# A four-layer decoder trunk: the layer-to-layer transpose by DMA instead of by TensorE

**Trace summary.** The page is one execution under the profiler, slowest core; times in us unless marked ns, Lnnn a source line. Parts: engine busy times, 40 slices in busy tenths (PEclk is TensorE's granted clock), DMA queues, the critical chain, the costliest instruction groups (busy, mean ns, idle before and its releaser), DMA issues.

```text
span 2757.7 us, 46855 instructions; the slowest of 8 cores (2751.7 to 2757.7 us)
## 1 busy us (share of the span) xinstructions
PE 2684.1 (97%) x14680; PEld 1419.0 (51%) x14680; DVE 1815.7 (66%) x2361; ACT 1450.6 (53%) x2083; POOL 502.2 (18%) x918
## 2 busy tenths in 40 slices
PE   4999999999999999999999999999999999999997
PEld 1444456665444445666544444666654444466664
DVE  2884488843888358883488736887358863788636
ACT  3663286632777237772376615766237751467522
POOL 2221122211122112221112211222102211122110
PEclk9999999999999999999999999999999999999999
DMA  9645574454854556444484546645458545754443
GB/s 180 107 70 81 92 169 66 66 83 68 212 82 75 76 119 133 68 74 73 94 198 72 77 73 142 115 66 85 66 116 167 78 70 77 175 85 65 72 70 107
DMA packets 128986, 273.27 MB, mean 99 GB/s; under 512 B 13936, under 2 KB 19056, under 8 KB 128240
## 3 DMA queue, kind: packets, MB, share of 16 engines
q0 software_dynamic: 107296, 191.18, 46.0%
q1 hardware_dynamic: 21456, 79.10, 8.8%
HBM read 424.03 MB, written 37.32 MB: 167 GB/s over the span
## 4 chain that ended last, share of the span: by engine, by line
PE 89%; DVE 6%; issue 3%; DMA 1%; ACT 1%; DVEq 0%; POOL 0%; ACTq 0%; POOLq 0%
PE ps L261 84%; DVE XV L709 3%; DVE XV L700 2%; PE ps L268 2%; PE ps L346 2%; DMA identb<-ident 1%; ACT junk L500 0%; DVE lnS L697 0%; PE ps L279 0%; DVE XV L718 0%; ACT XT L411 0%; DVE lnS L713 0%; PE ps L270 0%; DVE XC L546 0%; POOL wring L732 0%
## 5 line engine op out<-in xcount | busy, mean ns | idle before, releaser
L261 PE MATMUL ps<-xb,wring 128*128 128x384 bf16 (+1 forms) x10240 | 1927.4, 348 | 38.9 <-DMA identb<-ident 38.9
L261 PEld LDWEIGHTS ps<-xb,wring 128*128 128x128 bf16 x10240 | 1002.6, 98 | 918.2 <-issue 48.9
L732 POOL DMA_DIRECT2D wring<-wall x704 | 383.7, 548 | 1689.5 <-PE ps L261 1448.3
L474 ACT ACTIVATE XC<-ps,der 128x384 f32<-128x384 f32 (+1 forms) x160 | 98.4, 625 | 572.3 <-PE ps L261 308.8
L658 DVE SCALAR_TENSOR_TENSOR XC<-XC,ps 128x384 f32<-128x384 f32 (+1 forms) x160 | 97.3, 608 | 444.6 <-PE ps L261 444.6
L437 ACT ACTIVATE SGC<-ps,parT 128x384 f32<-128x384 f32 (+1 forms) x160 | 98.8, 623 | 325.5 <-PE ps L261 325.4
L546 DVE SCALAR_TENSOR_TENSOR XC<-XR,parT,XC 128x1024 f32<-128x1024 bf16 (+1 forms) x192 | 263.5, 1372 | 5.0 <-DVE XC L546 0.5
L261 PE MATMUL ps<-pb,wring 128*128 128x384 bf16 (+1 forms) x1280 | 259.5, 347 | 0.0
L261 PE MATMUL ps<-qb,wring 128*128 128x384 bf16 (+1 forms) x1280 | 259.5, 347 | 0.0
L346 PE MATMUL ps<-wring,mb 128*128 128x512 bf16 x1088 | 240.5, 379 | 0.0
L667 DVE SCALAR_TENSOR_TENSOR V<-V,ps 128x384 f32<-128x384 f32 (+1 forms) x160 | 97.3, 608 | 144.4 <-PE ps L261 144.4
(11 more groups left out here) (75 smaller groups left out, 2382.4 us busy)
## 6 DMA issues: line engine op xcount, KB each, us to landing
wring<-wall POOLq DMA_DIRECT2D x704, 256.0 KB, 4.8
xscr<-XV SPq DMA_DIRECT2D x51, 512.0 KB, 3.8
XV<-xscr SPq DMA_DIRECT2D x51, 512.0 KB, 6.1
XV<-xin SPq DMA_DIRECT2D x17, 512.0 KB, 5.2
y<-XV SPq DMA_DIRECT2D x17, 512.0 KB, 3.4
GB<-gb_d SPq DMA_DIRECT2D x4, 1024.0 KB, 14.1
xb<-xT POOLq DMA_DIRECT2D x3, 768.0 KB, 56.3
xb<-xT POOLq DMA_DIRECT2D x2, 1024.0 KB, 26.9
```

The costliest lines, as they stand in the source:

```text
L261: ins = e.matmul(ps[:, bk, 0:N], wring[:, s, k * 128:(k + 1) * 128], src[:, k, o + col:o + col + N], start=(k == 0), stop=(k == NCH - 1))
L474: e.activation(out=XC[:, col:col + N], in_=ps[:, BANK["g1", f, j, t][0], 0:N], func=AF.Tanh, bias=dv(4, l, j), scale=0.5).then_inc(S["a_s1 ...
L732: e.dma_start(out=wring[:, n % NSLOT, :], in_=wall[n // NU // 2, n % NU]).then_inc(S["d_w%d" % (n % NSLOT)], 16)
```

**Starting point.**

| What | us |
|---|---|
| median of three runs | 2759.43 |
| profiled execution | 2759.3 |
| its span on the slowest core | 2757.7 |
| PE busy in that span | 2684.1 (97%) |
| DVE busy | 1815.7 (66%) |
| ACT busy | 1450.6 (53%) |

**Computes.**

```python
z = x @ w_in + b_in                       # 1024 -> 8 * 1024
xr, gr, cb, cc, ch, gc, g_rnn, g_conv = jnp.split(z, SPLITS, axis=-1)
xr_c, c4_new = _causal_dwconv(c4_buf, xr, conv4_w); xr_c = xr_c + conv4_b
hs, hT = _rglru(xr_c, h0, reset, w_rg_a, b_rg_a, w_rg_x, b_rg_x, rg_lambda)
y_rnn = (hs * jax.nn.silu(gr)) @ w_rnn_out
v, c3_new = _causal_dwconv(c3_buf, cc * ch, conv3_w)
y_conv = (cb * v * jax.nn.silu(gc)) @ w_conv_out
m = jax.nn.sigmoid(g_rnn) * y_rnn + jax.nn.sigmoid(g_conv) * y_conv
x = _layernorm(ALPHA * x + m @ w_out, ln_g, ln_b)
```

**Change tried.** The matmul transposes, their PSUM banks, their evictions and the identity matrix are gone. SyncE issues one transposing DMA a block from `XT` to `xb`, one block later than the store, with two semaphores by the parity of the block. The cast into `XT`, and phase `f + 2`, wait for them. The bank table has no "tr" groups any more, so all later banks are numbered anew.

```diff
@@ pe_prog
-            def turn(f, b):
-                bk = bank("tr", f, b, 0)
-                e.wait_ge(S["a_xt"], blk(f, b))
-                dst = ps[:, bk, :].bitcast(BF16)
-                for c in range(NCH):
-                    ins = e.transpose(dst[:, c * 128:(c + 1) * 128], XT[:, (blk(f, b) - 1) % 2, c * 128:(c + 1) * 128],
-                                      identb[:])
-                ins.then_inc(S["p_tr"], 1)
-
-            e.wait_ge(S["d_id"], 16)
...
                 if f >= 2:
-                    e.wait_ge(S["a_xb"], blk(f - 2, NB[h] - 1))
+                    for z in range(2):
+                        e.wait_ge(S["d_tr%d" % z], 16 * ((blk(f - 2, NB[h] - 1) + 1 - z) // 2))
...
-                if tail:
-                    turn(f - 1, NB[1 - h] - 3)
-                    turn(f - 1, NB[1 - h] - 2)
...
-                    if b >= 3 and l < DEPTH - 1:
-                        turn(f, b - 3)
@@ act_prog
-            def take_turned(f, b):
-                e.wait_ge(S["p_tr"], blk(f, b))
-                o = COL0[f % 2] + b * 128
-                e.activation(out=xb[:, :, o:o + 128],
-                             in_=ps[:, BANK["tr", f, b, 0][0], :].bitcast(BF16).rearrange("p (c n) -> p c n", n=128),
-                             func=AF.Copy).then_inc(S["a_xb"], 1)
-
             def cast_block(f, b):
                 n = blk(f, b) - 1
                 e.wait_ge(S["v_x"], n + 1)
                 if n >= 2:
-                    e.wait_ge(S["p_tr"], n - 1)
+                    e.wait_ge(S["d_tr%d" % (n % 2)], 16 * (n // 2))
                 e.activation(out=XT[:, n % 2, :], in_=XV[:, n % NXV, :], func=AF.Copy).then_inc(S["a_xt"], 1)
@@ pool_prog
-            e.dma_start(out=identb[:], in_=ident_d).then_inc(S["d_id"], 16)
@@ sp_prog
+            def turn(n):
+
+                l, b = divmod(n, 17)
+                if l == DEPTH - 1:
+                    return
+                e.wait_ge(S["a_xt"], n + 1)
+                e.dma_start_transpose(out=xb[:, :, b * 128:(b + 1) * 128], in_=XT[:, n % 2, :]).then_inc(
+                    S["d_tr%d" % (n % 2)], 16)
...
                     load(n + NXV - 1)
+                    if b not in (0, 8):
+                        turn(n - 1)
+                    if b in (7, 16):
+                        turn(n)
```

More of the change, by code:

```diff
@@ L89, in pe_groups @@
         n = NT[f % 2]
-        tail = f > 0 and (f - 1) // 2 < DEPTH - 1
-        nb = NB[(f - 1) % 2]
         out += [("xr", f, 0, t) for t in range(n)]
-        if tail:
-            out += [("tr", f - 1, nb - 3, 0), ("tr", f - 1, nb - 2, 0)]
         for c in range(NCH):
             out += [("cc", f, c, t) for t in range(n)]
-            if c == 0 and tail:
-                out.append(("tr", f - 1, nb - 1, 0))
             out += [(k, f, c, t) for k in ("ch", "gc") for t in range(n)]
@@ L109, in pe_groups @@
                 out += [(k, f, j, t) for t in range(n) for k in ("g1", "g2", "yr", "yc")]
[L110 to L113, removed]
+        out += [("o", f, b, 0) for b in range(NB[f % 2])]
     return out
 EMPTIED = {"xr": "a_xr", "cc": "a_cc", "ch": "v_u", "gc": "a_gc", "ga": "a_ta", "gx": "a_tx", "cb": "v_cb",
-           "gr": "a_sg", "g1": "a_s1", "g2": "a_s2", "yr": "v_y1", "yc": "v_y2", "o": "v_v", "tr": "a_xb"}
+           "gr": "a_sg", "g1": "a_s1", "g2": "a_s2", "yr": "v_y1", "yc": "v_y2", "o": "v_v"}
 def bank_table():
@@ L135, in bank_table @@
                 k2, f2, i2, t2 = holder[bank]
-                cnt = blk(f2, i2) if k2 in ("o", "tr") else seq(f2, i2, t2)
+                cnt = blk(f2, i2) if k2 == "o" else seq(f2, i2, t2)
                 if (EMPTIED[k2], cnt) not in before:
@@ L147 @@
 SIGNALS = [
-    "p_xr", "p_cc", "p_ch", "p_gc", "p_ga", "p_gx", "p_cb", "p_gr", "p_g1", "p_g2", "p_yr", "p_yc", "p_o", "p_tr",
+    "p_xr", "p_cc", "p_ch", "p_gc", "p_ga", "p_gx", "p_cb", "p_gr", "p_g1", "p_g2", "p_yr", "p_yc", "p_o",
     "a_der", "a_xr", "a_cc", "a_gc", "a_ta", "a_tx", "a_av", "a_ex", "a_mu", "a_sg", "a_s1", "a_s2", "a_sq", "a_sd",
-    "a_xt", "a_xb",
+    "a_xt",
     "v_const", "v_c4", "v_xcb", "v_sc", "v_p", "v_u", "v_c3", "v_cb", "v_q", "v_tx", "v_y1", "v_y2", "v_m", "v_v",
@@ L157 @@
     "g_zero", "g_xh", "g_uh", "g_xr", "g_u",
-    "d_par", "d_id", "d_wab", "d_st", "d_so", "d_gb",
+    "d_par", "d_wab", "d_tr0", "d_tr1", "d_st", "d_so", "d_gb",
 ] + ["d_w%d" % i for i in range(NSLOT)] + ["d_x%d" % i for i in range(5)] + [
@@ L184, in build_nc @@
     gb_d = nc.dram_tensor("gb_d", [DEPTH, 128, 2, D], F32, kind="ExternalInput").ap()
-    ident_d = nc.dram_tensor("ident", [128, 128], F32, kind="ExternalInput").ap()
     y = nc.dram_tensor("y", [NTOK, D], F32, kind="ExternalOutput").ap()
@@ L224, in build_nc @@
         epst = sb("epst", [128, 1], F32)
-        identb = sb("identb", [128, 128], BF16)
         ps = es.enter_context(nc.psum_tensor("ps", [128, 8, 512], F32))
@@ L300, in pe_prog @@
                         proj("cc", f, c, t, xb)
-                    if c == 0 and tail:
-                        turn(f - 1, NB[1 - h] - 1)
                     for t in range(n):
@@ L419, in act_prog @@
                     cast_block(f - 1, NB[1 - h] - 1)
-                    take_turned(f - 1, NB[1 - h] - 3)
-                    take_turned(f - 1, NB[1 - h] - 2)
                 for c in range(NCH):
@@ L431, in act_prog @@
                                      bias=par(l, 3, c)).then_inc(S["a_cc"], 1)
-                    if c == 0 and tail:
-                        take_turned(f - 1, NB[1 - h] - 1)
                     for t, (col, np_, ns) in enumerate(TL[h]):
@@ L507, in act_prog @@
                             cast_block(f, b - 1)
-                        if b >= 3:
-                            take_turned(f, b - 3)
         def dve_prog(e):
@@ L901, in _prep_inputs @@
         "gb_d": np.ascontiguousarray(np.broadcast_to(gb[:, None], (DEPTH, 128, 2, D))),
-        "ident": np.eye(128, dtype=np.float32),
     }
```

**Estimate beforehand.** VectorE's normalization was taken to set the output stage's pace, with TensorE running without waits outside it. From 2759 us, 28 removed and 168 added for late transposes gave 2899; the prediction was 2900 us, range 2728 to 3150.

**Outcome.** Run time went up by 3.0%.

The changed kernel is slower: the ratio to the kernel before is 1.0298, with a 95% interval of 1.0268 to 1.0327. The median of its four runs, 3060.68 us, says little, since in two of them one die ran at a lower clock; the other two took 2840.01 and 2842.92 us, against 2759.43.

What follows compares the result with a forecast made beforehand.

Steps and rivals of the forecast that it cites:

- the output stage goes at VectorE's pace of 4.17 us a block: Output stage: VectorE's normalization starts a block every 4.17 us, so a block's eight matmul transposes (0.45 us) cost nothing there.
- some 28 us leave TensorE's path: Seams and start: about 23 us of last-cast waits and transposes go in six seams, perhaps 5 us at the start.
- the new waits are ScalarE's: Output stage: ScalarE's cast of block n now waits until the transpose of block n-2 has landed.
- TensorE can run ahead some 12 us: Behind a late last cast: TensorE can run ahead until its eight banks are full, about 12 us.
- the price, 10.5 us for each transpose: SyncE's queue: each 256 KB transposing DMA takes 10.5 us, between 3.8 and 30 us, so the queue falls behind 4.17.
- the loss predicted from the price, 168 us: Stages with transposes: time added by late last casts, three times (33 + 23), 168 us.
- (33 and 23): Loss in us behind nine-block and eight-block stages, with last casts 45 and about 35 us late.
- the steady part of the prediction's mechanism: Output stage: casts wait for the transpose two blocks earlier, as transposes at 10.5 us fall behind the 4.17 us pace.
- The rival: Output stage: transposes run like plain copies, under 4.17 us each, hidden behind VectorE, giving 2732 us; no chance of its own.

**Why the prediction was right, and where its steps failed.**

The prediction was slower, 2900 us, in a range of 2728 to 3150; the kernel took 2840.01 and 2842.92 us, 1.0298 times the time before (1.0268 to 1.0327).

The main cause of the measured outcome: ScalarE's cast of a block waits for the transposing DMA two blocks earlier, and at the end of each output stage that DMA is caught in a burst of eight weight loads. The burst was in the kernel before as well, where 512 KB stores behind it took up to 13.5 us to land (3.8 at the median) and no cast waited for them. In the changed kernel the transposes landed after 6.7 us at the median and 19.9 at worst, the casts waited 146.6 us for them, and TensorE waited 116 us for what came behind the casts. Both halves were taken away by themselves. With the weight loads held until the stage's transposes had landed, the slowest transpose took 8.2 us and the kernel 2765.7 to 2772.38 us, 1.0033 times the time before instead of 1.0298: some 73 of the 82 us came back. With the weight burst left in, but cast buffers that are reused late enough that no engine waits, transposes took up to 32.9 us, TensorE waited 3.8 us in the whole run past the start, and the kernel took 2792.5 us on a chip where the kernel before took 2818.57, 0.9% less; three of its runs (2787.21 to 2793.77) lie below all seven of the kernel before (2811.31 to 2824.65).

Point by point:

- That the output stage goes at VectorE's pace of 4.17 us a block, so that taking the matmul transposes out buys nothing inside it: right. The stage without any transposes has that pace too, and the interval that holds it took 352.52 us after the change and 351.92 before.
- That some 28 us leave TensorE's path, 23 at the seams between the phases and 5 at the start: right in size. The start gave 7.9 us (the first output stage begins at 316.70 us instead of 324.62). The kernel in which no engine waits for a transpose came out 26 us under the kernel before on its chip (2818.57 - 2792.5), the start included; the runs of the kernel before lie 13 us apart there, so this is rough.
- That the new waits are ScalarE's, in front of the cast, for the transpose two blocks earlier: right, and the way by which the whole loss came.
- That TensorE can run ahead some 12 us before its banks are full: right in size. In the seam looked at it ran 64 more matmuls, 13.98 us, before it stopped.
- The term that failed was the price, 10.5 us for each transpose, all alike and one after another, a geometric middle between a plain copy's 3.8 us and eight in a row, 30 us (worked out, that middle is 10.7). Measured was 6.0 us at the median without the weight burst (3.3 to 8.2), and in the quiet part of a stage the transposes were issued 4.16 us apart and overlapped. So the loss predicted from the price, 168 us, came out as about 110 (82 net, with the 28 that were gained). It was not 10 us larger behind nine blocks than behind eight either, as the price made it (33 and 23): the intervals grew by 14.1 to 17.6 and by 12.8 to 15.4 us. The Trainium skill, "VectorE: DVE Perf Modes", section "The three transpose paths", has 1309 ns for 128x128; eight in a row, by it, would be the same 10.5 us, an estimate. The trace does not bear that sum out: one DMA of all eight pieces landed after 6.0 us.
- The direction was in part luck. With the measured 6.0 us in place of 10.5 the prediction's own sum has the last cast of a nine-block stage 14 us late, 2 more than TensorE can bridge, and that of an eight-block stage 8 us late, which it bridges: 2759 - 28 + 6 = 2737 us, no slowdown. A price that was too high stood in for a burst that was missing.
- What made most of the loss was not in the prediction at all: the weight loads that start when the stage's last matmul frees their slots. They stood in the trace of the kernel before, eight loads issued from 713.59 us on, and so did the late stores; the prediction took the median of the stores, 3.8 us, and not their worst, 13.5. Of the 110 us some 73 are the burst. The other 37, found by subtraction, are put down to the steady part of the prediction's mechanism: without the burst the casts still waited 77.9 us, at most 4.9 at a time, since a transpose is issued a block after its cast and lands 6 us later, with two buffers. A cast that waits also holds up ScalarE's pass over a later block (the sum of squares for the normalization), and VectorE's normalization with it: VectorE waited 106.7 us for that pass in the changed kernel, 28.6 without the burst and 11.6 in the kernel before. The prediction's sum has no such term.
- The rival, that a transposing DMA runs like a plain copy and is therefore hidden, was right in that it lands like a copy, wrong in the time of under 4.17 us, and wrong in its conclusion. "Advanced Engine Details and Errata" of the Trainium skill, section "X-Bar Transpose (TRN2)", says that such DMAs are as fast as regular ones; the runs agree on the landing: 6.7 us transposing, 6.5 with a plain copy of the same 256 KB, 6.4 with that copy in 2 KB pieces. But plain copies did not hide either: with them the casts waited 154.8 and 147.1 us.
- One other explanation was tried and fell, and one run only moved the wait. With the transpose put ahead of the load that waits for a store in SyncE's queue, the kernel took 2848.4 us. With nine cast buffers in a place that VectorE writes early in the next phase, the time was 1.0386 times that of before, as VectorE then waited 146.2 us for the same late transposes; that run decided nothing about the cause.

What stays open: why the burst delays SyncE's transfers as much as it does. The busy share of the core's 16 DMA engines in the seam of 686.5 to 752.4 us was 0.93, against 0.78 in the same seam of the kernel before (679.1 to 733.9); whether bandwidth or the order of the packets in the engines sets the 15 us was not separated. Nor is it shown why 256 KB land later (6.0 us) than the stores of 512 KB (3.8 in the kernel before). By the landings in the trace, 38 of the 45 transposes issued behind a load landed 0.8 to 2.6 us after that load, so the price may be in the main the wait for the transfers ahead in the queue; with the transposes ahead of the load, but still behind the store, the median stayed at 6.5 us.

**What to carry to other kernels.**

A transfer that takes over an engine's work is priced at the moment at which it runs, beside what else is released then. The worst landing of a similar transfer tells more of that than the median (13.5 us against 3.8 here). Look for the bursts, such as prefetches that all wait for one last matmul. Before asking how fast it is, look at who waits for it: late transposes cost 82 us net where an engine in the path waited to refill two buffers, and nothing that the trace shows where nine buffers were reused later, block by block. More buffers help only if their next writer comes late too.

**What the runs showed of the hardware.**

The issue of a transposing DMA holds SyncE for 1.8 us at the median, a plain one of the same 256 KB for 0.70. Behind the weight burst the transposing issue held it up to 11.4 us, and up to 16.5 where the casts did not wait; the plain copies' issue never took over 1.9 us. Stores of 512 KB in the same queue land late behind the burst as well, with transposes or without: up to 13.5 us in the kernel before; the one on the chain of the changed kernel took 13.58. That transfers from two queues hinder each other agrees with the Trainium skill, "DMA: Bandwidth & Descriptors", section "Rules for kernel authors": all issuing engines run on the same 16 DMA engines and interleave.

A seam costs TensorE clock too. In the stage and seam of 686.5 to 752.4 us the granted clock was 0.88 of 2.4 GHz on average, against 0.97 in 679.1 to 733.9 us of the kernel before. It was 1.00 up to 718.24 us, with TensorE busy throughout, and 0.76 from there to 752.4 us, with TensorE busy for 13.2 of 34.2 us. When work began again (752.4 to 754.28 us) it was 0.50, the lower of the two levels, 1.2 GHz, and the first run of 96 matmuls took 21.98 us where later ones took 20.72.
